# Neighbourhood attention issued for pairs of heads, with one filler product per pair

## What was changed

Units become 32 pairs of heads. Per pair there is one filler of 512 columns, as there was per unit; two score products go to two banks, four transposes fill one bank of 512 columns, and one copy of 512 columns takes them out, on DVE for even pairs and on ACT for odd ones. The weights have three buffers instead of two, in an idle slot of the ring. One DVE operation takes the minima of both heads together. ACT takes the exponentials of the meta scores once per group (after one DVE shift) instead of once per unit, and DVE sums them. The meta product accumulates into the bank of the values, which a product with zeros has opened once per group, so that the copy to SBUF, the separate addition and the separate scaling become one scaling from PSUM.

```diff
-        self.P, self.PT = cut(2048, self.W), cut(2560, self.W)
+        spare = ring[:, HIGH_SLOTS[1]].rearrange("p k c -> p (k c)")
+        self.P = [spare[:, 512 * i:512 * i + 512] for i in range(3)]
+        self.PT = [spare[:, 1536 + 512 * i:2048 + 512 * i] for i in range(2)]
...
+        self.zero = uflat[:, 2048:2176]
...
     def act(self, act, step):
-        for u in range(self.UNITS):
-            g, _, b, j, h = self.unit(u)
-            act.wait_ge(self.neg, u + 1)
+        def weights(q):
+            g, _, j, _ = self.pair(q)
             if j == 0 and g >= 2:
                 act.wait_ge(self.comb, g - 1)
-            mn = self.mn[:, u % 2:u % 2 + 1]
...
+            act.wait_ge(self.neg, q + 1)
+            for i in range(2):
+                x = self.P[q % 3][:, self.W * i:self.W * i + self.W]
+                ins = act.activation(x, x, ACT.Exp, bias=self.mn[:, g % 2, j + i:j + i + 1], scale=-1.0,
+                                     accum_out=self.sum[:, g % 2, j + i:j + i + 1])
+            ins.then_inc(self.exp, 1)
+        def meta_weights(g):
+            act.wait_ge(self.sub, g + 1)
+            act.activation(self.Pm[g % 2], self.Pm[g % 2], ACT.Exp).then_inc(self.meta_exp, 1)
+        weights(0)
+        for p in range(self.PAIRS):
+            if p + 1 < self.PAIRS:
+                weights(p + 1)
+            if p % 2:
+                act.wait_ge(self.turned, p + 1)
+                if p >= 2:
+                    act.wait_ge(self.pv, p - 1)
+                act.activation(self.PT[p % 2], bank[4 + p % 2][:, :], ACT.Copy).then_inc(self.copied_act, 1)
+            if p % 4 == 3:
+                meta_weights(p // 4)
...
     def pool(self, pool):
+        pool.memset(part(self.zero), 0.0)
         pool.memset(self.vm[1], 0.0).then_inc(self.clear, 1)
     def dve(self, dve, step):
-        def meta_scores(g):
-
+        def by_head(x):
+            return x.rearrange("p (h k) -> p h k", h=8)
+        def meta_maxima(g):
             dve.wait_ge(self.s_meta, g + 1)
+            step(dve.tensor_copy(self.Sm[g % 2], bank[0][:, self.W:self.W + 8 * NM]))
+            step(dve.tensor_reduce(self.mx[:, g % 2], by_head(self.Sm[g % 2]), AX.X, ALU.max))
+        def scores(q):
+            g, _, j, _ = self.pair(q)
+            dve.wait_ge(self.product, 2 * q + 2)
+            if j == 0:
+                meta_maxima(g)
+            c = q // 2
+            dve.wait_ge(self.bias_in[c % 2], 16 * (c // 2 + 1))
+            if q >= 3:
+                dve.wait_ge(self.turned, q - 2)
+            for i in range(2):
+                w = slice(self.W * i, self.W * i + self.W)
+                ins = dve.tensor_tensor_reduce(self.P[q % 3][:, w], bank[2 * (q % 2) + i][:, 0:self.W],
+                                               self.bias_at(c)[:, 2 * (q % 2) + i], -1.0, 3e38, ALU.add, ALU.min,
+                                               self.mn_grid[:, q % 2, i:i + 1])
+            step(ins)
+            dve.scalar_tensor_tensor(self.mn[:, g % 2, j:j + 2], self.mx[:, g % 2, j:j + 2], -1.0, self.mn_grid[:, q % 2],
+                                     ALU.mult, ALU.min).then_inc(self.neg, 1)
+        def meta_shift(g):
             if g >= 2:
-                dve.wait_ge(self.exp, 8 * g - 8)
...
+                dve.wait_ge(self.p_turned, g - 1)
+            dve.wait_ge(self.neg, 4 * g + 4)
+            dve.tensor_tensor(by_head(self.Pm[g % 2]), by_head(self.Sm[g % 2]),
+                              self.mn[:, g % 2].unsqueeze(2).broadcast_to([128, 8, NM]), ALU.add).then_inc(self.sub, 1)
+        def sums(g):
+            dve.wait_ge(self.exp, 4 * g + 4)
+            dve.wait_ge(self.meta_exp, g + 1)
+            step(dve.tensor_reduce(self.sum_meta, by_head(self.Pm[g % 2]), AX.X, ALU.add))
+            step(dve.tensor_tensor(self.total, self.sum[:, g % 2], self.sum_meta, ALU.add))
+            step(dve.reciprocal(self.rinv, self.total))
+        def scale(g):
+            dve.wait_ge(self.o_meta, g + 1)
+            dve.tensor_tensor(self.place(g).rearrange("p (h e) -> p h e", h=8),
+                              bank[6 + g % 2][:, :].rearrange("p (h e) -> p h e", h=8),
+                              self.rinv.unsqueeze(2).broadcast_to([128, 8, AD]), ALU.mult).then_inc(self.comb, 1)
+        def take_meta_weights(g):
             dve.wait_ge(self.p_turned, g + 1)
-            dve.tensor_copy(self.PmT, bank[7][:, 256:384]).then_inc(self.p_taken, 1)
...
+            if g + 1 < self.GROUPS:
+                dve.wait_ge(self.product, 8 * g + 14)
+            if g:
+                dve.wait_ge(self.o_meta, g)
+            dve.tensor_copy(self.PmT, bank[1][:, self.W:self.W + 128]).then_inc(self.p_taken, 1)
         scores(0)
-        for u in range(self.UNITS):
...
+        scores(1)
+        for p in range(self.PAIRS):
+            if p % 2 == 0:
+                dve.wait_ge(self.turned, p + 1)
+                if p >= 2:
+                    dve.wait_ge(self.pv, p - 1)
+                dve.tensor_copy(self.PT[p % 2], bank[4 + p % 2][:, :]).then_inc(self.copied, 1)
+            if p % 4 == 0 and p:
+                take_meta_weights(p // 4 - 1)
+            if p + 2 < self.PAIRS:
+                scores(p + 2)
+            if p % 4 == 2:
+                meta_shift(p // 4)
+            if p % 4 == 0 and p:
+                sums(p // 4 - 1)
+            if p % 4 == 2 and p > 2:
+                scale(p // 4 - 1)
+        take_meta_weights(self.GROUPS - 1)
         sums(self.GROUPS - 1)
-        combine(self.GROUPS - 1)
...
         def meta_scores(g):
             hg, b = g // 4, g % 4
-            if g:
-                pe.wait_ge(self.s_taken, g)
-                pe.wait_ge(self.p_taken, g - 1) if g > 1 else None
             for p in range(4):
-                ins = pe.matmul(bank[7][:, 2 * NM * p:2 * NM * (p + 1)], qT[:, 4 * hg + p, NM + 128 * b:NM + 128 * b + 128],
+                o = self.W + 2 * NM * p
+                ins = pe.matmul(bank[0][:, o:o + 2 * NM], qT[:, 4 * hg + p, NM + 128 * b:NM + 128 * b + 128],
                                 self.km[:, 4 * hg + p], start=True, stop=True)
             ins.then_inc(self.s_meta, 1)
-        def scores(u):
-            g, _, b, j, h = self.unit(u)
-            if j == 0:
-                meta_scores(g)
+        def scores(q):
+            g, b, _, h = self.pair(q)
             k0 = NM + self.KEY0[b]
-            pe.matmul(bank[u % 2][:, 0:self.W], head(qT, h, NM + 128 * b, NM + 128 * b + 128),
...
+            for i in range(2):
+                ins = pe.matmul(bank[2 * (q % 2) + i][:, 0:self.W], head(qT, h + i, NM + 128 * b, NM + 128 * b + 128),
+                                head(kT, h + i, k0, k0 + self.W), start=True, stop=True)
+                ins.then_inc(self.product, 1)
+        def copied(q):
+            pe.wait_ge(self.copied_act if q % 2 else self.copied, q // 2 + 1)
+        def values(q):
+            g, b, j, h = self.pair(q)
             if j == 0 and g >= 2:
                 pe.wait_ge(self.comb, g - 1)
-            if u == 8:
+            if q == 4:
                 pe.wait_ge(odd_in.vmid, 96)
-            o = bank[4 + g % 2][:, AD * j:AD * j + AD]
-            v0, v1 = self.values(b)
-            hs = slice(AD * h, AD * h + AD)
-            pe.matmul(o, self.PT[u % 2][:, 0:128], v0[:, hs], start=True, stop=False)
-            pe.matmul(o, self.PT[u % 2][:, 128:256], v1[:, hs], start=False, stop=True).then_inc(self.pv, 1)
+            if j == 0:
+                pe.matmul(bank[6 + g % 2][:, :].rearrange("p (a c) -> p a c", a=4), high(self.zero),
+                          high(self.zero).unsqueeze(1).broadcast_to([128, 4, 128]), start=True, stop=False)
+            copied(q)
+            for i in range(2):
+                o = bank[6 + g % 2][:, AD * (j + i):AD * (j + i) + AD]
+                for part_, v in enumerate(self.values(b)):
+                    c = self.W * i + 128 * part_
+                    ins = pe.matmul(o, self.PT[q % 2][:, c:c + 128], v[:, AD * (h + i):AD * (h + i) + AD],
+                                    start=False, stop=False)
+            ins.then_inc(self.pv, 1)
         def turn_meta(g):
-            if g + 1 < self.GROUPS:
-                pe.wait_ge(self.s_taken, g + 2)
-            pe.transpose(bank[7][:, 256:384], self.Pm[g % 2], ident[:, :]).then_inc(self.p_turned, 1)
+            pe.wait_ge(self.meta_exp, g + 1)
+            pe.transpose(bank[1][:, self.W:self.W + 128], self.Pm[g % 2], ident[:, :]).then_inc(self.p_turned, 1)
         def meta_values(g):
+            if g % 4 == 0:
+                pe.wait_ge(self.v_in, 128 * (g // 4 + 1))
             pe.wait_ge(self.p_taken, g + 1)
-            if g:
-                pe.wait_ge(self.comb, g)
-            pe.matmul(bank[6][:, :], self.PmT, self.vm[g // 4], start=True, stop=True).then_inc(self.o_meta, 1)
+            pe.matmul(bank[6 + g % 2][:, :], self.PmT, self.vm[g // 4], start=False, stop=True).then_inc(self.o_meta, 1)
         pe.wait_ge(self.prep, 2)
```

(112 more changed lines are left out.)

## The program it belongs to

```python
def row_block(r):
    q_row = lax.dynamic_index_in_dim(qg, r, axis=1, keepdims=False)
    k_band = lax.dynamic_slice_in_dim(kg, rs, wr, axis=1)
    v_band = lax.dynamic_slice_in_dim(vg, rs, wr, axis=1)
    s_band = jnp.einsum('bqhd,brkhd->bhqrk', q_row, k_band).astype(f32)
    s_band = jnp.where(col_in[:, None, :], s_band + bias, -jnp.inf)
    s_meta = jnp.einsum('bqhd,bkhd->bhqk', q_row, km).astype(f32)
    p = jax.nn.softmax(jnp.concatenate([s_meta, s_band], axis=-1), axis=-1)
    return (jnp.einsum('bhqk,bkhd->bqhd', p[..., :N_META], vm)
            + jnp.einsum('bhqk,bkhd->bqhd', p[..., N_META:], v_flat))
```

## Baseline

| what | value |
|---|---|
| median of 3 runs | 2145.85 us (2143.98 to 2147.67) |
| profiled execution: its time, its span | 2143.45 us, 2141.4 us |
| PE busy | 1968.7 us (92%) |
| DVE busy | 1448.3 us (68%) |
| ACT busy | 1087.3 us (51%) |
| the attention stage | about 1329 to 1456 us of the span |

### One profiled run, no edit

How to read it: one execution, slowest core, us unless ns; L and a number is a source line. 1 busy time by engine, 2 the same in 40 slices (tenths; PEclk the granted TensorE clock), 3 DMA queues, 4 the chain that set the end, 5 groups by cost and what they waited for, 6 DMA issues and landing times. The chain is left out here.

```text
span 2141.4 us, 24511 instructions
## 1 busy us (share of the span) xinstructions
PE 1968.7 (92%) x9174; PEld 1276.4 (60%) x9174; DVE 1448.3 (68%) x1562; ACT 1087.3 (51%) x1069; POOL 475.6 (22%) x197
## 2 busy tenths in 40 slices
PE   6999999777599999999977999998849999999998
PEld 4777745456366665666645777666626666666664
DVE  4736145534788989888864542664378898989886
ACT  3440232311477777777753222442147777777765
POOL 1000000010133424243313220000013343435340
PEclk9999976987799999999987999999869999999999
DMA  5221110015399999999943222231539999999994
GB/s 171 79 79 53 69 79 13 1 64 208 136 369 387 383 385 376 395 378 387 385 169 123 79 79 70 80 116 64 204 139 370 380 384 386 384 389 376 385 382 146
DMA packets 151814, 487.40 MB, mean 228 GB/s; under 512 B 17060, under 2 KB 25764, under 8 KB 151752
## 3 DMA queue, kind: packets, MB, share of 16 engines
q1 hardware_dynamic: 137168, 452.13, 55.8%
q0 software_dynamic: 7168, 17.32, 3.6%
q10 hardware_dynamic: 7416, 17.12, 2.1%
HBM read 467.56 MB, written 17.30 MB: 226 GB/s over the span
## 5 line engine op out<-in xcount | busy, mean ns | idle before, releaser
L627 DVE TENSOR_TENSOR ring_r<-ring,arena_r 128x4096 fp32r<-128x4096 f32 x192 | 841.5, 4421 | 14.2 <-ACT arena_r L622 13.8
L545 PE MATMUL bank<-arena_r 128*66 128x512 f32 x3072 | 760.2, 395 | 1.7 <-DVE arena_r L641 1.7
L622 ACT ACTIVATE arena_r<-ring 128x4096 fp32r<-128x4096 f32 x192 | 692.7, 3625 | 55.9 <-PE bank L545 29.4
L545 PEld LDWEIGHTS bank<-arena_r 128*66 128x66 f32 x3072 | 418.7, 137 | 286.8 <-issue 4.6
L545 PE MATMUL bank<-ring_r,arena_r 128*66 128x512 f32 x1536 | 396.8, 394 | 0.0
L545 PEld LDWEIGHTS bank<-ring_r,arena_r 128*66 128x66 f32 x1536 | 204.9, 137 | 132.1 <-DVE ring_r L627 0.4
L152 PE MATMUL bank<-ring_r 128*128 128x512 f32 x896 | 216.8, 393 | 0.0
L152 PEld LDWEIGHTS bank<-ring_r 128*128 128x128 f32 x896 | 166.0, 188 | 35.3
L731 POOL DMA_INDIRECT arena<-h_normed,small x32 | 130.0, 4063 | 28.9 <-POOL small L728 27.9
L152 PE MATMUL bank<-ring_r,arena_r 128*128 128x512 f32 (+1 forms) x488 | 121.0, 409 | 15.6 <-DVEq L123 9.9
L235 DVE TENSOR_TENSOR ring_r<-ring,ring_r 128x4096 fp32r<-128x4096 f32 x18 | 79.6, 4422 | 71.5 <-ACT ring_r L230 70.9
(11 more groups left out here) (276 smaller groups left out, 1849.3 us busy)
## 6 DMA issues: line engine op xcount, KB each, us to landing
ring<-in_expert_w_gate SPq DMA_DIRECT2D x64, 2048.0 KB, 11.5
ring<-in_expert_w_up SPq DMA_DIRECT2D x64, 2048.0 KB, 11.7
ring<-in_expert_w_down SPq DMA_DIRECT2D x64, 2048.0 KB, 10.6
ring<-in_even_w_in SPq DMA_DIRECT2D x8, 2048.0 KB, 9.4
ring<-in_odd_w_in SPq DMA_DIRECT2D x6, 2048.0 KB, 8.9
uT<-in_rpb_tiles SPq DMA_DIRECT2D x14, 512.0 KB, 3.8
ring<-in_even_w_out SPq DMA_DIRECT2D x2, 2048.0 KB, 8.4
arena<-h_mid ACTq DMA_DIRECT2D x8, 512.0 KB, 5.1
```

What stands on the lines that cost most here:

```text
L545: ins = pe.matmul(bank[banks[half]][0:CAP, :], high(lhs[a_](4 * rows + k)), high(w(k)), start=(rows == 0 and (a_, b_, k) == (0, 0, 0)), st ...
L622: act.activation(high(self.wh[self.HIGH_OF[j]]), ring[:, s], ACT.Copy).then_inc(self.w_hi, 1)
L627: dve.tensor_tensor(high(ring[:, s]), ring[:, s], part(self.wh[self.HIGH_OF[j]]), ALU.subtract).then_inc(self.w_lo, 1)
```

## A guess before measuring

TensorE's own issue was taken to bound the attention stage: 0.57 us less for each of 32 pairs (18 us), 2.4 us back, about 1 us off the tail, giving 2145.85 - 17 = 2129 us; predicted 2130 us, range 2121 to 2143 us.

## Measured

Faster: a run takes 1.2% less time than it did.

The kernel with the change takes 2118.81 us, median of four runs (2118.08 to 2119.82), against 2145.74 us before (four runs, 2143.98 to 2147.67): a ratio of 0.9875, 95% interval 0.9858 to 0.9892, 27 us faster. The forecast was 2130 us with a range of 2121 to 2143 us, so the direction was right and the gain too small by more than the range allows.

The account below looks back on a forecast made before the run.

Parts of the forecast that it names:

- TensorE's own issue bounds the stage: Attention stage: PE is busy for the whole 20 us of a stretch at clock 1.00, so its issue sets the time.
- Two score products cost 1.10 us: Scores of a pair in the attention stage: one start plus two streams of about 0.45 us, estimated at 1.10 us.
- The other terms of the pair: Rest of a 2.89 us pair on PE: values 0.94 us, one filler 0.32 us, four transposes 0.53 us.
- The zero product gives back 2.4 us: Product with zeros, once per group: adds about 0.3 us for each of 8 groups, 2.4 us back.
- a little less gain if PE waits at group borders: Borders between groups in the attention stage: PE may wait there and lessen the gain a little, no size given.
- shorter tail: Tail after the last values: loses the separate addition, about 1 us saved.
- DVE and ACT do not set the pace, and the lookahead covers the chain: Attention stage: both had a third or more free; third buffer and two pairs of lookahead give scores-to-transposes some 5 us.
- With half the fillers the clock may fall: Attention stage: PE gaps lower the clock to 0.79, stage 131 us against 121, end 2156 us; any slower end 0.10.

## Looking back

### Why the forecast of 2130 us was too slow

**The main cause.** Of the 27 us gained, some 20 hang on issuing the score products of two heads next to each other, with enough buffers behind them. Each contracts over 64 rows, the even head on partitions 0 to 63 and the odd one on 64 to 127, and the two ran side by side: four instructions took 0.63 us to the start of the next product, as long as two took before. With both products on the same 64 partitions (the even head's scores computed twice, the odd head's left out) and nothing else changed the kernel took 2130.94 us instead of 2118.81, 12 us more. With the values issued between the two products six of ten executions had a median of 2138.8 us, 20 us more, and the other four, slower still, took 2151 to 2175 us. The further 8 us go with the second entry into and exit from half-height products: one costs 0.63 us alone and adds 0.42 us behind another on the same rows, so about 0.2 us lie outside its streaming, and the values between two of them took 1.04 us instead of 0.92. The Trainium skill, in TensorEngine Tiling (Array Packing), section Key Properties, states that different tiles can load weights and multiply in parallel, and that changing the tiling mode drains the engine. The trace agrees with the first: the second product adds nothing to the 0.63 us on the other 64 partitions and 0.42 us on the same ones. With the second it is in keeping, by the 0.2 us, but no run shows that a drain is what they are.

From start to start, two heads went from 3.46 us to 2.40 us: 0.63 us off the score products (20 us over 32 pairs), 0.32 off the filler, 0.09 off the transposes and 0.02 off the values. Together that is 34 us over 32 pairs, of which the group borders take 5.4 us back.

**"TensorE's own issue bounds the stage": right.** PE was busy for all of 1380 to 1400 us before and for 19.95 of 20 us after. A second filler per pair added its 0.22 us to three pairs in four. The exception was missed: in the first pair of a group PE waits for exponentials (transposes 0.44 us behind the filler's start instead of 0.32). The chain in the trace after the change:

```profile
1382.52 0.16 DVE L1847 SCALAR_TENSOR_TENSOR small<-small 128x2 f32<-128x2 f32 x1
1382.81 0.68 DVE L1867 TENSOR_TENSOR arena<-bank,small 128x512 f32<-128x512 f32 x1
1383.53 0.51 ACT L1775 ACTIVATE ring<-ring,small 128x256 f32<-128x256 f32 x1 [4.58 <-DVE arena L1867]
1384.67 0.42 PEld L2016 LDWEIGHTS bank<-ident,ring 128*128 128x128 f32 x4 [0.28 <-ACT ring L1775]
```

The minima of the pair (L1847) are there at 1382.68, but ACT starts 0.85 us later, right behind DVE's scaling of an earlier group (L1867). The code makes it wait: before the first exponential of a group, ACT waits for the scaling of the group two before. In the trace ACT waits for that scaling six times between 1350 and 1430 us. No run took this wait away. Early in the stage PE also waits once, for 0.69 us, behind a load of bias.

**"Two score products cost 1.10 us": the step that failed.** It was taken as one start and two streams of about 0.45 us, one behind the other, and it measured 0.63 us; that the two could run at the same time was not considered. The other terms of the pair were good: values 0.92 us measured against 0.94, filler 0.32 against 0.32, transposes 0.53 against 0.53. The pair so came out at 2.89 us in the forecast and at 2.40 us on the chip; the 0.47 us of this term over 32 pairs are 15 us. The group borders took 3 us more than forecast, which leaves 12 us, against the 11 us by which the time was missed. The trace of the kernel before already held the answer, in the only place where it issues two heads in a row, ahead of its loop. Its timeline there:

```profile
1328.99 0.70 PE L1939 MATMUL bank<-arena 64*128 64x256 f32 x4
```

Four instructions of two heads in 0.70 us, where one head's two take 0.70 us everywhere else in the stage.

**"The zero product gives back 2.4 us": right for the product, too low for the group.** Beside its pairs a group costs 2.41 us now (12.01 less four times 2.40) and 1.73 us before (15.49 less eight times 1.72), 0.68 us more, 5.4 us in all. The zero product is 0.34 us of it (1388.63 to 1388.97), and the late exponentials 0.27 us (0.12 us of wait, and transposes of 0.68 us instead of 0.53). The forecast had named a little less gain if PE waits at group borders, without a number. Its 1 us for the shorter tail was right: from the end of the last products with the values to the output projection 2.5 us pass instead of 3.5.

**"DVE and ACT do not set the pace, and the lookahead covers the chain": right for the changed kernel, and not free.** Neighbouring score products alone, in the kernel before, gained nothing (2148.00 us against 2144.84). With two banks of scores and two buffers of weights PE waited for DVE's minima twice per group, 0.57 and 0.70 us, so that a group at the full clock took 14.6 us instead of 15.5 where 13.0 had been expected; and in three of the five groups seen the granted clock was only 0.80 to 0.89, which cost the rest. In the changed kernel PE has no such wait for DVE. The rewrite for pairs is what turns the 20 us into time; which part of it does so, the banks, the third buffer or the work taken off DVE, no run tells apart. The forecast did not count that room as the condition that it is.

**"With half the fillers the clock may fall": a real danger that did not come.** The kernel before with half its fillers kept 1.00 until about 1417 us and then ran at 0.50 for over 40 us; five of ten executions took 2159 to 2166 us, the other five 2133 to 2139 us. The forecast priced the danger at 10 us over the kernel before, from a stage of 121 us that the trace has at 128; where it came, it measured 14 to 21 us. The changed kernel has as few fillers, but its stage is 27 us shorter with as many score products, transposes and products with the values. All four executions lay within 2 us, and the profiled one ran at 1.00 from 1340 us to the end of the stage. With its score products kept apart, and so with groups of 15.15 us again, four of ten executions took 2151 us or more, and the profiled one of them ran at 0.50 between 1440 and 1450 us. So the fall came where the same few fillers stood in longer groups; that this is what separates the kernels is argued and was not isolated, and four executions are few to say that the changed kernel never falls. The saving of the 32 fillers was worth 8 us in the kernel before and, measured the other way by adding them back, 4 us in the changed one.

### What to carry to other kernels

When two products contract over at most 64 rows and lie on different halves of the partitions, do not add their durations: look in the trace for a place where two of them are issued in a row, even a single one ahead of a loop, and price the pair from it. Issue them next to each other, into different banks, and give the engines behind them a second set of banks and buffers, or the time comes back as waits. Before a filler is thinned out, run the kernel ten times and not three: the times can fall into two clusters, as in the kernel before with half of its fillers, where their medians lie 28 us apart.

### What the runs showed of the hardware that was not expected

- A busy TensorE can lose its clock. With PE at 40.00 us busy in 40 us the granted clock was 0.50, in the kernel before with half of its fillers. Busy time in the profile counts instructions under way and does not tell how full the array is.
- The start of the changed stage is slower than before: PE waits 1.5 us, by the code for GpSimd to clear two buffers, where it had waited 0.75 us for ACT; the granted clock is 0.71 between 1335 and 1340 us, and the two warming products are 3.64 us under way instead of 1.98. The steady part pays for it many times.
- The first layer, whose code is unchanged, reached its output projection at 438.2 us after the change and at 434.8 us before. The changed kernel with its score products kept apart, with both on the same partitions, or with a second filler shows 438.0 to 438.4 us, and with no filler 434.8 us; the kernel before with half of its fillers shows 435.4 us, and with neighbouring score products 434.7 us. About 3 us thus hang on something other than the edited stage, and the 24 us between the two profiled executions are the 27.1 us of the stage and 0.8 us behind it, less the 4.2 us by which it starts later. The cause of the 3 us stays open, and differences of that size between these kernels should not be read as the stage's.
